# Finished mLSTM rows: transposed by DMA into the mixed outputs, and scaled there by ScalarE 512 tokens at a time

## The edit

The two transposes on TensorE into a PSUM bank, and the two evictions by ScalarE that scale them by the norm's weights, are taken out of step `f5`. In their place SyncE issues two transposing DMA transfers from `ob` straight into `mixT`, 700 ns of the estimated clock after `f4` instead of 3600. A new step `f6`, every fourth chunk, scales the 512 tokens of both feature rows in place in `mixT`, 7000 ns of the estimated clock after the fourth chunk's transfers are issued.

```diff
                 def f5():
-                    tp = bankb(5)
-                    S.group('pe', [(lambda k=k: P.transpose(tp[:, 128 * k:128 * k + 128], ob[i].ap[:, 128 * k:128 * k + 128], identb))
-                                   for k in range(2)], reads=[ob[i], 'const'], writes=['B5'])
-                    F.now += 2 * T128
+                    S.dmas('sp', [(mixT[:, 8 + 2 * h + k, csl(c)], ob[i].ap[:, 128 * k:128 * k + 128]) for k in range(2)],
+                           reads=[ob[i]], writes=mk(8 + 2 * h, c, c + 1) + mk(9 + 2 * h, c, c + 1), sem='ox%d' % (c % 4),
+                           transpose=True)
+
+                def f6():
                     for k in range(2):
-                        S.op('act', lambda k=k: A.activation(mixT[:, 8 + 2 * h + k, csl(c)], tp[:, 128 * k:128 * k + 128], AF.Copy,
-                                                             scale=gmcol[:, 2 * h + k:2 * h + k + 1]),
-                             reads=['B5', 'constg'], writes=mk(8 + 2 * h + k, c, c + 1))
-                F.chain((100, f0), (700 if c > 0 else 1700, f1), (600, f2), (800, f3), (2000, f4), (3600, f5))
+                        row = 8 + 2 * h + k
+                        S.op('act', lambda row=row: A.activation(mixT[:, row, 128 * c - 384:128 * c + 128], mixT[:, row, 128 * c - 384:128 * c + 128],
+                                                                 AF.Copy, scale=gmcol[:, row - 8:row - 7]),
+                             reads=['constg'], writes=mk(row, c - 3, c + 1))
+                F.chain((100, f0), (700 if c > 0 else 1700, f1), (600, f2), (800, f3), (2000, f4), (700, f5), *([(7000, f6)] if c % 4 == 3 else []))
```

## What the kernel has to compute

```python
hm = (h_fwd + h_bwd).transpose(0, 2, 1, 3)                # (B, S, H, dv), 4 heads, dv = 256
hm = jax.nn.sigmoid(mo.astype(f32)).reshape(B, S, MLSTM_HEADS, MLSTM_V_DIM) * hm
hm = rmsnorm(hm, mlstm_norm_g.reshape(MLSTM_HEADS, MLSTM_V_DIM))
mlstm_out = hm.reshape(B, S, MLSTM_WIDTH).astype(x.dtype) * jax.nn.silu(mz)
y = jnp.concatenate([attn_out, mlstm_out], axis=-1) @ w_out
return x + y.astype(x.dtype)
```

## The kernel as it stood

| | before |
|---|---|
| measured time, median of 2 runs | 4089.62 us (4087.28 to 4091.96) |
| profiled execution, its own time | 4101.17 us |
| profiled span, slowest core (core 2) | 4099.8 us |
| spans of all cores | 4076.5 to 4099.8 us |
| TensorE busy | 3959.9 us, 97% |
| VectorE busy | 1983.7 us, 48% |
| ScalarE busy | 1631.1 us, 40% |
| GpSimd busy | 946.7 us, 23% |
| DMA, mean of the span | 87 GB/s |
| share of TensorE in the chain that ended last | 90% |

### Profiler output for the unedited kernel

The page is one execution under the profiler, slowest core; times in us unless marked ns, Lnnn a source line. Parts: engine busy times, 40 slices in busy tenths (PEclk is TensorE's granted clock), DMA queues, the critical chain, the costliest instruction groups (busy, mean ns, idle before and its releaser), DMA issues.

```text
span 4099.8 us, 73228 instructions; the slowest of 8 cores (4076.5 to 4099.8 us)
## 1 busy us (share of the span) xinstructions
PE 3959.9 (97%) x24102; PEld 2081.1 (51%) x24102; DVE 1983.7 (48%) x4993; ACT 1631.1 (40%) x3479; POOL 946.7 (23%) x1301
## 2 busy tenths in 40 slices
PE   4899899999999999999999999999999999999999
PEld 2444454565554445445466555444544546665544
DVE  3654454456653344445455556334544445455521
ACT  3464456344430026555644433002655563233300
POOL 2443330122210043333021211005333311111100
PEclk8789999999999999999999999999999999999999
DMA  8345420734316630111033211663101100110254
GB/s 219 81 71 73 74 49 1 211 117 116 93 47 214 220 111 28 34 35 38 6 130 119 98 42 45 216 220 103 29 23 36 36 21 22 42 42 22 73 186 153
DMA packets 137395, 358.41 MB, mean 87 GB/s; under 512 B 15040, under 2 KB 64576, under 8 KB 122432
## 3 DMA queue, kind: packets, MB, share of 16 engines
q1 hardware_dynamic: 120816, 318.01, 23.5%
q0 software_dynamic: 16208, 35.72, 6.0%
HBM read 295.02 MB, written 102.76 MB: 97 GB/s over the span
## 4 chain that ended last, share of the span: by engine, by line
PE 90%; DMA 3%; DVE 3%; issue 2%; ACT 1%; POOL 1%; SPq 0%; DVEq 0%; ACTq 0%; POOLq 0%
PE PP L1189 16%; PE PP L1095 16%; PE PP L681 10%; PE PP L763 8%; PE PP L725 8%; PE PP L948 8%; PE PP L776 7%; PE PP L989 7%; PE PP L801 2%; DMA arena<-c_rope 1%; PE PP L1059 1%; PE PP L1062 1%; PE PP L468 1%; PE PP L698 1%; PE PP L834 1%
## 5 line engine op out<-in xcount | busy, mean ns | idle before, releaser
L770 ACT ACTIVATE arena<-PP 128x1024 bf16<-128x1024 f32 x768 | 771.0, 1025 | 158.5 <-PE PP L763 156.7
L1095 PE MATMUL PP<-WR,hT 128*128 128x512 bf16 x3072 | 696.2, 379 | 0.1
L1189 PE MATMUL PP<-WR,mixT 128*128 128x512 bf16 x3072 | 669.4, 379 | 0.0
L681 PE MATMUL PP<-WR,hT 128*128 128x512 bf16 (+1 forms) x3072 | 581.9, 332 | 11.1 <-DMA WR<-w_A 11.1
L1189 PEld LDWEIGHTS PP<-WR,mixT 128*128 128x128 bf16 x3072 | 298.9, 98 | 352.8
L763 PE MATMUL PP<-mixT 128*128 128x512 bf16 x1536 | 463.0, 384 | 5.1 <-ACT arena L770 4.2
L776 PE MATMUL PP<-arena,mixT 128*128 128x512 bf16 x1536 | 462.4, 383 | 2.3 <-ACT arena L770 2.3
L1095 PEld LDWEIGHTS PP<-WR,hT 128*128 128x128 bf16 x3072 | 298.6, 98 | 320.1 <-issue 0.3
L725 PE MATMUL PP<-hT,WR 128*128 128x512 bf16 x1536 | 413.2, 384 | 33.5 <-DMA WR<-w_Z 20.7
L681 PEld LDWEIGHTS PP<-WR,hT 128*128 128x128 bf16 x3072 | 301.5, 99 | 252.2 <-issue 42.9
L659 POOL TENSOR_TENSOR mixT<-arena 128x384 f32<-128x384 f32 (+1 forms) x192 | 196.0, 1021 | 927.1 <-DVE arena L640 887.7
(11 more groups left out here) (155 smaller groups left out, 4566.7 us busy)
## 6 DMA issues: line engine op xcount, KB each, us to landing
arena<-x SPq DMA_DIRECT2D x192, 256.0 KB, 3.8
y<-arena SPq DMA_DIRECT2D x192, 256.0 KB, 4.0
mixT<-x SPq DMA_DIRECT2D x38, 1024.0 KB, 6.9
arena<-c_rope SPq DMA_DIRECT2D x192, 128.0 KB, 2.0
WR<-wd_OUT SPq DMA_DIRECT2D x12, 2048.0 KB, 10.1
xnd<-arena SPq DMA_DIRECT2D x32, 512.0 KB, 3.0
arena<-xnd SPq DMA_DIRECT2D x32, 512.0 KB, 5.9
WR<-wd_QKV SPq DMA_DIRECT2D x8, 2048.0 KB, 8.4
```

Source lines behind the costliest of these rows:

```text
L681: S.group('pe', [(lambda kc=kc: P.matmul(pv[:, 0:ncol], hT[:, kc, T * 128:(T + 1) * 128], W[:, kc, c0:c0 + ncol], start=(kc == 0), stop=(k ...
L770: S.op('act', lambda: A.activation(PT[t % NPT].ap, spair[t % 2][:, 0:1024], AF.Exp, scale=128.0 ** -0.5), reads=spn[t % 2], writes=[PT[t % ...
L1095: S.group('pe', [(lambda kc=kc: P.matmul(bank(b), hT[:, kc, csl(c)], W[:, kc, 0:512], start=(kc == 0), stop=(kc == KC - 1))) for kc in ran ...
L1189: S.group('pe', [(lambda kc=kc: P.matmul(bank(b), mixT[:, kc, csl(T)], W[:, kc, 0:512], start=(kc == 0), stop=(kc == KC - 1))) for kc in r ...
```

## A guess before measuring

TensorE, busy for all 60 us of an output-stage window, was taken as the bound. 4089.6 us less 21 us of transposes, with nothing for ScalarE or the transfers, gave 4068 us, range 4056 to 4100 us.

## On the chip

Change in run time: +2.6%.

The changed kernel is slower: 4200.55 us against 4094.18 us for the kernel before, measured beside it, a ratio of 1.026 with a 95% interval of 1.0248 to 1.0272. That is about 106 us more, where 21 us less were forecast.

The account below looks back on a forecast made before the run.

Parts of the forecast that it names:

- The change can gain what it takes off TensorE, 21 us: mLSTM output stage: removing 192 transpose pairs of 0.11 us each from fully busy TensorE gains 21 us.
- A transfer may take 5.9 us unseen, and lands in about 2: Reuse of the finished rows' buffer two chunks later: 5.9 us available; a plain 128 KB transfer lands in 2.0 us.
- a slow transfer as slow at every chunk, 10 us each, 4470 us: Transfers landing in 10 us add 2.1 us per chunk, 192 times: about 4470 us; slower by over 2% had chance 0.15.
- ScalarE is off the path, so nothing is counted: ScalarE loses two evictions (0.82 us together) per chunk, gains two wider ones per four chunks; counted as no time change.
- the scaling, set 7 us behind the issue, waits only behind a slower landing: ScalarE's new scaling, 7 us behind the transfers' issue, waits only if landing is still slower than 5.9 us; no cost added.

## Afterwards

### Why the prediction was wrong

**The main cause.** The change made the kernel 2.6% slower, and the larger part of it is that ScalarE, which works in order, waits at the start of the mLSTM state stages for transfers that land late, so that its evictions come late and TensorE waits. In the traces TensorE's wait for these evictions grew from 2.5 to 57.8 us, and the state stages from 727 to 782 us, some 10 us of it (an estimate) because the granted clock fell to half around the long waits. Two transfers are late. The last transposing transfers of a head are issued among the loads of 2 MB of weights and 1 MB of the next sequence, and in the first two sequences they land after 10 us and more instead of 2.3; the new scaling step waits for them. And the next sequence's own load is issued later than before, 6.6 us later into one of the stages, because SyncE first stands at the transposing transfers until VectorE has finished the rows, and each of them holds its queue for over 1 us. With both of ScalarE's waits moved later (and the next sequence's load with its wait), the kernel took 4150 us, 56 us less than with the change, and TensorE's wait was 3.5 us; with only the scaling moved 23 us came back, with only the next sequence's norm 8.

**The second cause is the order of the steps.** Taking out the transposes also took out an advance of the builder's estimated clock by 128 ns per chunk. VectorE's and ScalarE's steps came into another order, a chunk of the output stage took 4.42 us instead of 4.13 (4.36 with the order alone changed), and TensorE waited for VectorE to free the gate banks. The kernel before with that one line left out, and no transposing transfer, was 0.58% slower (0.31 to 0.85%), with output stages of about 68.2 us instead of 66.3; the changed kernel with the clock advanced again was some 39 us faster than without it.

**"The change can gain what it takes off TensorE, 21 us": wrong.** TensorE was busy for all 60 us of a window, so the prediction took it for the only bound. It was one of two. VectorE and ScalarE form a loop: VectorE waits 0.59 us per chunk for a ScalarE step that waits for VectorE. With the old order put back and the transposes gone, this loop still took 4.13 us per chunk, the same as a chunk of the kernel before, and the undisturbed output stages took 66.1 to 66.6 us against 66.2 to 66.6. The 21 us were worth nothing. The kernel before showed the loop: in a window of 50 us of an output stage VectorE waited for ScalarE once in every round of 4.13 us, mostly for 0.59 us, and never for TensorE. The period alone does not show it, as the steps of every engine come once a chunk.

**"A transfer may take 5.9 us unseen, and lands in about 2": right in the middle of a stage, wrong at its end.** The landing was 2.2 to 2.4 us where nothing else was queued. The Trainium skill (VectorE: DVE Perf Modes, The three transpose paths) gives 1309 ns for such a transpose by DMA; here SyncE's queue was held 1.1 to 1.25 us by each and the data had landed after 2.2 to 2.4 us, and the measurement decides. The prediction looked at a window in which SyncE's queue moved 3 GB/s, and priced a slow transfer as slow at every chunk, 10 us each, 4470 us. What happened was 10 to 22 us for 16 of the 384 transfers, all at head boundaries of the first two sequences, where the weights and the next sequence are loaded. The Trainium skill (DMA: Bandwidth & Descriptors, Two DMAs through the same engine are not ordered) states that within one queue of one DMA engine descriptors start in order but are pipelined; here the transfers of SyncE's queue all landed in the order of issue.

**"ScalarE is off the path, so nothing is counted": this is the step that failed for the main cause.** The prediction said that the scaling, set 7 us behind the issue, waits only behind a slower landing. That was right, and it happened: ScalarE waited 35.9 us in it in the first two sequences. But the prediction gave such a wait no price, since it counted ScalarE as off the path. At the start of a state stage ScalarE is on it: the evictions that TensorE needs stand behind the wait, and TensorE lost 57.8 us to them. Nor did the prediction count what stands behind the transfers on SyncE's queue. The Trainium skill's rule to issue a transfer early and wait for it late (DMA: Bandwidth & Descriptors, Rules for kernel authors) agrees with the 56 us that came back when the waits were moved later.

**What stays open.** With ScalarE's waits moved later and the estimated clock advanced again the kernel took 4132 us, still 0.74% (0.51 to 0.96%) above the kernel before. The traces place this in the first sequence, where weights are also written back and loaded by a second queue, and in the output projections, where the wait for the next sequence's normalised rows grew from nothing to 10.7 us. That these are the same late issues and landings is likely from their waits, and was not tried. In this kernel too TensorE's granted clock fell to half after waits; from its busy time at the half clock that is some 13 us of what remains, an estimate. The moved wait for the next sequence's norm was not told apart from its load, which moved with it. Nor was it tried to give the transposing transfers a queue of their own. It may not spare all of them: two that were issued at 848.52 and 849.66 us, with no load ahead of them on SyncE's queue, landed after 17.7 and 16.8 us, right behind a weight load of 2 MB that GpSimd's queue had issued at 847.86 us and that landed at 866.06 us.

### What to carry to other kernels

An engine that is busy for the whole of a window is not thereby the only bound: look for a loop among the other engines, in which each waits for the other in every round and none for the busy engine, before counting work taken off it as a gain. An engine that is off the path in one stage can stand on it in the next: give each new wait a price where the engine's next steps are needed. A transfer that waits for computed data holds back everything that its in-order issuer has behind it, and here it landed behind the loads that were ahead of it, so its price is read at stage boundaries, where the big loads are, and not in the quiet middle. Where a builder places steps by an estimated clock, removing an instruction also moves the clock: compare the order of every engine's steps, not only the lines of the diff.

### What the runs showed of the hardware

A transposing transfer of 32 KB held SyncE's queue for 1.1 to 1.25 us, where a plain one of 1 to 2 MB mostly held it for 0.3 to 0.6 us, so a pair per chunk takes 2.3 us of its 4.4. The 384 transfers added 61,440 packets on the hardware queue (182,256 less 120,816), 160 each. Away from the large loads they mostly landed in 2.2 to 2.4 us, and behind a weight load, a write-back and a load of x in up to 22 us, of SyncE's own queue or of GpSimd's. TensorE's granted clock was 1.00 before a wait of 7.2 us (2242.6 to 2249.7 us), 0.50 (1.2 of 2.4 GHz) from 2245.8 to 2252.6 us, and 1.00 after that.
